# Two projections and a recurrence: tile order, early weight splits, half the taps on GpSimd, another order of masks

**Profiler page.** The page is one execution under the profiler, slowest core; times in us unless marked ns, Lnnn a source line. Parts: engine busy times, 40 slices in busy tenths (PEclk is TensorE's granted clock), DMA queues, the critical chain, the costliest instruction groups (busy, mean ns, idle before and its releaser), DMA issues. The chain is left out here.

```text
span 975.1 us, 25570 instructions; the slowest of 8 cores (960.5 to 975.1 us)
## 1 busy us (share of the span) xinstructions
PE 850.0 (87%) x11084; PEld 797.8 (82%) x11084; DVE 559.9 (57%) x1080; ACT 348.0 (36%) x794; POOL 178.8 (18%) x203
## 2 busy tenths in 40 slices
PE   4898875789999974598999997499999879999997
PEld 4797874689999952588888896499999879989996
DVE  4866874926987669366657764622220146743376
ACT  6467654622323146333333322140000240331165
POOL 0000010002214234655546620010000010000000
PEclk9999988769999888588979999699999999999999
DMA  9645401064667100100000000998887868978992
GB/s 254 183 131 151 128 24 67 10 177 121 198 183 225 59 24 1 39 4 4 4 4 5 4 5 3 310 358 287 291 263 269 309 182 237 347 253 295 258 263 68
DMA packets 112691, 146.26 MB, mean 150 GB/s; under 512 B 4738, under 2 KB 87426, under 8 KB 112580
## 3 DMA queue, kind: packets, MB, share of 16 engines
q1 hardware_dynamic: 112580, 144.63, 48.3%
HBM read 144.08 MB, written 0.52 MB: 148 GB/s over the span
## 5 line engine op out<-in xcount | busy, mean ns | idle before, releaser
L2527 PE MATMUL be_ps<-be_x,be_raw 128*128 128x130 f32 (+2 forms) x1792 | 205.0, 276 | 4.3 <-ACT be_x L2649 3.9
L2527 PEld LDWEIGHTS be_ps<-be_x,be_raw 128*128 128x128 f32 x1792 | 203.5, 192 | 5.5 <-issue 3.3
L245 PE MATMUL gp_acc<-xn_hi,wg_high 128*128 128x390 f32 (+1 forms) x216 | 54.9, 340 | 25.0 <-DVE wg_low L232 10.7
L1223 POOL TENSOR_TENSOR mixer<-rp_edge 128x256 f32<-128x256 f32 (+1 forms) x22 | 32.2, 1480 | 178.7 <-DVE rp_edge L258 178.7
L245 PEld LDWEIGHTS gp_acc<-xn_hi,wg_high 128*128 128x128 f32 x216 | 39.4, 204 | 29.5 <-DVE wg_low L232 10.7
L245 PE MATMUL rp_acc<-xn_hi,wr_high 128*128 128x390 f32 (+1 forms) x256 | 61.0, 330 | 0.0
L2689 ACT ACTIVATE be_gate<-be_gate_in 128x130 f32<-128x130 f32 (+1 forms) x44 | 15.7, 357 | 123.5 <-DVE be_gate_in L2846 123.4
L245 PE MATMUL rp_acc<-xn_lo,wr_high 128*128 128x390 f32 (+1 forms) x256 | 59.5, 325 | 0.0
L245 PE MATMUL rp_acc<-xn_hi,wr_low 128*128 128x390 f32 (+1 forms) x256 | 59.1, 323 | 0.0
L1839 PE MATMUL rw_ps<-rw_mx,rw_xt 64*64 64x32 f32 x1280 | 46.6, 222 | 6.4 <-DVE rw_mx L2130 5.3
L245 PE MATMUL gp_acc<-xn_lo,wg_high 128*128 128x390 f32 (+1 forms) x216 | 52.2, 327 | 0.0
(11 more groups left out here) (358 smaller groups left out, 1774.7 us busy)
## 6 DMA issues: line engine op xcount, KB each, us to landing
be_raw<-in_ffn_gate SPq DMA_DIRECT2D x44, 512.0 KB, 5.7
be_raw<-in_ffn_up SPq DMA_DIRECT2D x44, 512.0 KB, 6.1
be_raw<-in_ffn_down SPq DMA_DIRECT2D x38, 512.0 KB, 7.1
ada<-in_ada SPq DMA_DIRECT2D x32, 512.0 KB, 5.5
be_raw<-in_conv_in SPq DMA_DIRECT2D x24, 512.0 KB, 5.3
rows<-in_ada SPq DMA_DIRECT2D x16, 512.0 KB, 7.1
wr_raw<-in_w_rwkv SPq DMA_DIRECT2D x14, 512.0 KB, 5.8
wg_raw<-in_w_gla SPq DMA_DIRECT2D x13, 512.0 KB, 8.4
```

Source lines behind the costliest of these rows:

```text
L245: mm = pe.matmul(acc[:, s % 2, b, 0:(last - first) * HB], part[:, s % 2, k], x[:, k, first * HB:last * HB], start=(k == 0 and part is self ...
L1223: ins = pool.tensor_tensor(out_of(s, first, last), x[:, first:last, 0:BLK], x[:, first:last, 2:HB], ALU.add)
L2527: mm = pe.matmul(bank(n, columns), raw[:, piece % R, at * P:(at + 1) * P], x_of(k), start=(k == 0), stop=(k == len(tiles) - 1))
```

**Starting point.**

- median of 3 runs: 977.01 us (976.02 to 977.12)
- profiled execution, its own time: 976.9 us
- its span, slowest core (core 6): 975.1 us (cores 960.5 to 975.1 us)
- TensorE busy: 850.0 us, 87%
- VectorE busy: 559.9 us, 57%
- ScalarE busy: 348.0 us, 36%
- GpSimd busy: 178.8 us, 18%
- granted TensorE clock, core 6: 0.921 of full

**Reference program.**

```python
xn = rms_norm(h, norm_mix_pre[i])
z = xn @ w_in[i]                       # both projections, from one weight matrix
z_rwkv, z_gla = z[..., :RWKV_IN_WIDTH], z[..., RWKV_IN_WIDTH:]
...
# GLA: a 3-tap centred convolution over tokens, then silu; decays; a scan over chunks
qkv = jax.nn.silu(centred_dwconv(qkv, conv_w))
log_a = jax.nn.log_sigmoid(jnp.einsum('btdr,drc->btdc', a_lo, a_up) + a_b) / GLA_GATE_TEMP
...
# RWKV: for each token, in both directions
sa = jnp.einsum('bhij,bhj->bhi', S, -kk_t)
S = S * w_t[:, :, None, :] + sa[..., None] * b_t[:, :, None, :] + v_t[..., None] * k_t[:, :, None, :]
...
# the second block's modulation
mod = jax.nn.silu(c) @ ada_w[i] + ada_b[i]
```

**Patch.**

- The order of the GLA tiles becomes 0, 1, 2, 3, 7, 4, 8, 5, 6, 9, 10, 11, 12: tile 6 comes before tile 9. `LAST_FULL` is the place of tile 6 in that order, now 8.
- From step 9 on, ScalarE and VectorE split the weights of tiles 11 and 12 one step earlier than before.
- For tile 6 alone the weighing of the token after is done on GpSimd.
- The exponential of the suffix sums moves from step 9 to step 10 on ScalarE, and the multiplication of the keys by it from GpSimd to VectorE's step 12.
- The pieces of the modulation sums are spread differently over the GLA tiles (16 in all, as before), and the reductions of the last two groups (4 and 5) move behind the last tile of the RWKV projection.
- In the recurrence VectorE masks a level before it copies out the next block's scores, not after.

```diff
@@ -38,7 +38,7 @@
 TOK = BLK + HALO
 NT_G, NT_R = 13, 14
 FULL_G, FULL_R = 7, 9
-ORDER_G = [0, 1, 2, 3, 7, 4, 8, 5, 9, 6, 10, 11, 12]
+ORDER_G = [0, 1, 2, 3, 7, 4, 8, 5, 6, 9, 10, 11, 12]
 ORDER_R = [0, 1, 2, 3, 4, 9, 5, 10, 6, 11, 7, 8, 12, 13]
 DECAY = float(np.exp(-0.5))
 LEVELS = [1, 2, 4, 8, 16, 32, 64]
@@ -298,6 +298,7 @@
 
         SQUARE_AT = list(range(7)) + [1]
         CONVS = [n for n in range(NT_G) if 1 <= ORDER_G[n] < 9]
+        LAST_FULL = CONVS[-1]
         GATES = [n for n in range(NT_G) if ORDER_G[n] >= 9]
         sums_of_rest = acc[:, 0, 2, WB * HB:WB * HB + rest]
 
@@ -380,6 +381,8 @@
                 for b in blocks(n):
                     ins = act.activation(blend_of(n)[:, b], x[:, b, 0:BLK], ACT.Copy, scale=taps[:, t - 1, 0, b:b + 1])
                 ins.then_inc(before_made, 1)
+                if n == LAST_FULL:
+                    return
                 if nth:
                     act.wait_ge(blended, nth)
                 for b in blocks(n):
@@ -424,7 +427,10 @@
                 act.activation(by_token[:, at:at + src.shape[-1]], src, ACT.Sqrt, bias=eps(core, EPS_RMS), scale=1.0 / D
                                ).then_inc(rooted, 1)
             for s in range(2, NT_G + 3):
-                w.split_high(act, s + 1)
+                if s <= LAST_FULL + 1:
+                    w.split_high(act, s + 1)
+                if s > LAST_FULL:
+                    w.split_high(act, s + 2)
                 if s == 2:
                     act.wait_ge(around, 1)
                     act.wait_ge(share_made, 2)
@@ -444,7 +450,7 @@
                     act.activation(sizes[:, :, :], sizes[:, :, :], ACT.Exp, scale=-1.0).then_inc(exp_made, 1)
                     act.wait_ge(exp_made, 1)
                     act.activation(sizes[:, :, :], sizes[:, :, :], ACT.Ln, bias=1.0).then_inc(log_made, 1)
-                if s == 9:
+                if s == 10:
                     act.wait_ge(suffix, 1)
                     act.activation(to_end, to_end, ACT.Exp, scale=1 / 16).then_inc(suffix_exp, 1)
 
@@ -453,10 +459,13 @@
             pool.wait_ge(drained, 1)
             x = with_halo(0)
             pool.tensor_tensor(in_blocks(lora[:, :]), x[:, :, 0:BLK], x[:, :, 2:HB], ALU.add).then_inc(around, 1)
-            pool.wait_ge(suffix_exp, 1)
-            pool.wait_ge(shaped, 2)
-            pool.tensor_tensor(zs[:, 0:2], zs[:, 0:2], to_end, ALU.mult).then_inc(k_scaled, 1)
-            pool.wait_ge(k_scaled, 1)
+            pool.wait_ge(loaded, LOADS)
+            pool.wait_ge(drained, LAST_FULL + 1)
+            pool.wait_ge(blended, convs_before(LAST_FULL))
+            x, t = with_halo(LAST_FULL), ORDER_G[LAST_FULL]
+            for b in blocks(LAST_FULL):
+                ins = pool.tensor_scalar(after[:, b], x[:, b, 2:HB], taps[:, t - 1, 1, b:b + 1], None, ALU.mult)
+            ins.then_inc(after_made, 1)
 
         @block.vector
         def _(dve):
@@ -541,7 +550,7 @@
             dve.wait_ge(recip, 2)
             dve.wait_ge(share_made, 2)
             for s in range(1, NT_G + 2):
-                if s >= 2:
+                if 2 <= s != LAST_FULL + 2:
                     w.split_low(dve, s + 1)
                 if s - 1 < NT_G:
                     drain(s - 1)
@@ -550,6 +559,8 @@
                     mix_first()
                 if s - 2 in CONVS:
                     conv(s - 2)
+                if s == LAST_FULL + 1:
+                    w.split_low(dve, s + 2)
                 if 3 <= s < 5:
                     least_of(2 * s - 6)
                 if s < NT_G:
@@ -573,6 +584,9 @@
                     dve.tensor_scalar(zw[:, 0:2], zw[:, 0:2], 0.125, None, ALU.mult).then_inc(q_scaled, 1)
                 if 8 <= s < 12:
                     window_sum(s - 8)
+                if s == 12:
+                    dve.wait_ge(suffix_exp, 1)
+                    dve.tensor_tensor(zs[:, 0:2], zs[:, 0:2], to_end, ALU.mult).then_inc(k_scaled, 1)
 
         @block.tensor
         def _(pe):
@@ -1036,10 +1050,10 @@
 
 
 
-    BESIDE_ATTENTION, BESIDE_RWKV = [2] + [1] * 3 + [2, 2] + [1] * 7, [2, 3, 3, 3, 3, 2, 3, 2, 3, 2, 3, 3, 0, 0]
+    BESIDE_ATTENTION, BESIDE_RWKV = [2, 1, 1, 1, 2, 3, 0, 2, 2, 1, 1, 0, 0], [2, 3, 3, 3, 3, 2, 3, 2, 3, 2, 3, 3, 0, 0]
     EARLY, EARLY_SLOTS, LATE_SLOTS = sum(BESIDE_ATTENTION), 3, 5
     ENDS = np.cumsum([0] + BESIDE_ATTENTION + BESIDE_RWKV).tolist()
-    GROUPS = 6
+    GROUPS, LAST = 6, (4, 5)
 
     def __init__(self, core, ctx, dram_ada, c, mod, rows):
 
@@ -1099,7 +1113,7 @@
     def products_after(self, pe, beside):
 
         for m in self.pieces(beside):
-            if m % KD == KD - 1:
+            if m % KD == KD - 1 and m // KD not in self.LAST:
                 self.product(pe, m // KD)
 
     def take(self, dve):
@@ -1306,7 +1320,8 @@
                     modulation.products_after(pe, NT_G + s - 1)
                 if 6 <= s < 6 + HEAD_PAIRS:
                     key_norms(s - 6)
-            modulation.products_after(pe, NT_G + NT_R - 1)
+            for g in modulation.LAST:
+                modulation.product(pe, g)
 
 
 def rwkv_prepare(core, decay_in, lora, zk, cum, kk, b, dram, norms, lora_w, lora_a):
@@ -2177,6 +2192,8 @@
                 for n in levels:
                     if has_levels:
                         masks_of(t, n)
+                    if f is not None and n > 1:
+                        front_out(f, ("beta0", "beta1", "kappa0", "kappa1")[n - 2])
                     if f is not None and n == 5:
                         front_x(f)
                     if s is not None and n >= 4:
@@ -2185,8 +2202,6 @@
                         inverse_of(t, n)
                     if s is not None and n < 4:
                         state_part(s, n)
-                    if f is not None and n < 5:
-                        front_out(f, ("beta0", "beta1", "kappa0", "kappa1")[n - 1])
                 if s is None:
                     return
                 state_out(s, 1)
```

**Effect.** The edit saved 1.3% of the run time.

The changed kernel takes 965.51 us (median of 4 executions, 962.63 to 1017.92) against 977.07 us of the kernel before beside it: 11.6 us less by the medians, ratio 0.987, 95% interval 0.9838 to 0.9902. In some executions of any of these kernels, the one of 1017.92 us among them, one die runs at a lower clock and the time is some per cent longer; the ratios and comparisons of this document leave these executions out. The profiled execution took 962.6 us and its slowest core 960.8 us, against 975.1 us.

A forecast was written before the change was run, and what follows sets the result against it. TensorE was taken to bound the first projection except its end, which VectorE bounds. Gains of 5, 1.7 and 3 us sum to 9.7 us, less 1 us given back: 968.3 us, range 962.5 to 974.5.

The forecast's parts named there:

- the give-back: Whole kernel: 1 us of the gain lost to a lower TensorE clock where gaps close and to GpSimd disturbing VectorE.
- GLA projection, predicted 5 us: First projection: one tile boundary goes, another loses about 2.9 us and some 1 us more; 5 us gained.
- the step that VectorE and not TensorE ends the stage: First projection's end: VectorE has about 18 us of operations behind the last full tile, ending near 143 us instead of 149.
- The way to 980 us: Strongest opposite case: GpSimd's eight slow multiplications hold VectorE, the last convolution comes late, masks' order delays transposes; slower 0.06.
- Moved reductions, predicted 1.7 us: Second projection: two groups of modulation products go to the tail, one holding TensorE 1.84 us; 1.7 us gained.
- one of the two pays: Second projection: since the tail is VectorE's, only one of two moved groups of modulation products gains time, 1.7 us.
- Recurrence, predicted 3 us: Recurrence: masks no longer queue behind a 0.4 us copy of the next block's scores; 3 us counted of 5.3 us waits.

**Why the prediction was right, and which of its sizes were wrong.**

**The total.** 968.3 us was predicted, 9.7 us of gain less 1 us given back; 965.5 us was measured, 11.6 us of gain. The main cause of the measured outcome is the recurrence's new order, in which VectorE masks a level before it copies out the next block's scores. With this order alone the kernel before went from 975.8 to 964.9 us, the mean span of its cores from 968.5 to 958.7 us over 23 and 10 executions whose ranges don't touch; with the order undone in the changed kernel the profiled time went from 963.5 to 970.4 us. The other two parts are the moved reductions (4.5 us of the RWKV projection) and the end of the GLA projection (3.1 us there and 1.6 us in the stage behind it). The direction was right. That the total is within 3 us of the forecast is partly luck: one gain was put too high, two at half or less, one stage's at nothing, and the give-back had the wrong sign.

**GLA projection, predicted 5 us: 3.1 us in the stage and 1.6 us behind it.** The boundaries were read rightly: the wait of 3.50 us, made by the exponential on ScalarE and a pair of splits drawn out to 4.16 us by GpSimd's key product, is gone, and the pair takes 1.27 us. The Trainium skill, SBUF — State Buffer, section "SBUF: two separate sides", says that VectorE and GpSimd share one pair of ports, held by whichever instruction came first, for its whole length, when a VectorE instruction has two SBUF inputs and the GpSimd instruction reads SBUF. The trace agrees for this pair: 4.16 us beside GpSimd's two-input product, 1.30 us without it. What failed is the step that VectorE and not TensorE ends the stage, near 143 us, for which the prediction added up some 18 us of VectorE's operations. On the slowest core VectorE waited 3.08 us for TensorE's last tile, and the next stage began at 145.67 us. The prediction gave GpSimd's half of the taps only a share in 1 us of general give-back. They took 7.55 us for eight operations, where ScalarE needs 2.44 us. VectorE's sum waited 2.89 us for them; and the last tile, after 3.97 us of idleness, ran at 0.50 to 0.68 of the clock. With the taps back on ScalarE and nothing else changed the stage is 5.6 us shorter (130.2 us) and the kernel takes 954.96 us. The way to 980 us that the prediction named, that slow multiplications hold up the last convolution, was thus true in its outcome and too large in its price: the taps cost 5.6 us and left a gain of 3.1 us in the stage. Its mechanism was the wrong way round. They did not hold VectorE "as the key product did": VectorE's sum of two inputs, begun while one of them ran, took its usual 1.27 us, and VectorE was held only by waiting for the result. It was GpSimd that was slow beside VectorE: 0.73 to 1.59 us an operation while VectorE worked, 0.60 us as soon as it stood still. The port rule above, by which the first to come holds the ports, would have had VectorE wait too; the measurement decides here. That the ports are what slows GpSimd is not shown.

**The stage behind it, predicted nothing: 1.6 us.** On six of eight cores before, its first matmul came after an idle time of 2.1 to 3.7 us (3.66 us on the slowest) and the stage took 14.1 to 15.3 us; on the two where that idle time was 1.2 us it took 12.9 us. After the change it is 1.22 us and 12.8 to 12.9 us on every core: same work, full clock. The prediction priced the waits inside the GLA projection and not the one at its end.

**Moved reductions, predicted 1.7 us: 4.5 us.** Two groups of modulation products went to the stage's end, and "one of the two pays" was right: the chain on VectorE from the split for the last tile to the stage's end is 11.3 us before and after, so the reduction just ahead of that tile was free. The mis-sized term is the other one. 1.7 us stood for its 1.84 us on TensorE; the clock behind it was left out. In the kernel before, this reduction of 16 one-column products stands straight ahead of 16 two-column products, and behind the two the granted clock falls to 0.53 and 0.61 over 8 us (core 7), with TensorE busy all the time. Single groups of 16 narrow products, this one of two columns included once the reduction is gone, were never followed by a fall. Time at the lower clock in that part of the stage was 5.5 us a core before and 0.0 us in all five kernels with the reduction moved: 1.84 + 5.5 / 2 = 4.6 us. On the eight cores that had the pair and no fall the stage took 141.6 to 141.8 us against 140.1 us without the pair, close to the predicted 1.7 us.

**Recurrence, predicted 3 us: 6.5 us, and 6.9 us as the mean of four kernels against four.** The mechanism was right as far as it went: the wait for masks fell from 5.3 to 0.4 us, that for the last level's copies from 3.2 to 1.0 us. The net idle time fell by less, 1.9 us in the first 192 us of the stage, as other waits grew; the prediction's 3 us of 5.3 us was near that. What was missing is again the clock: 30.9 us at the lower level instead of 40.8 us on average, worth 4.9 us, with single profiles as far apart as 24.6 and 38.9 us in the new order. The transposes, which by the prediction might be delayed behind the moved copies, are hardly late: in the changed kernel TensorE waits for them 0.2 to 0.6 us a core.

**Give-back, predicted 1 us, to a lower clock as the gaps close and to GpSimd disturbing VectorE.** The clock went the other way. The mean granted clock over the span, averaged over the cores, was 0.922 before and is 0.928 after (0.902 and 0.922 in the recurrence): with fewer gaps it stood higher. The Trainium skill, TensorE: Matmul & The Clock Gate, section "What's actually happening", says that the array stands at 1.2 GHz by default and that activity releases it to 2.4 GHz. By that a closed gap helps, and the gaps here agree: 12.9 us against 15.0 us for the same stage. The fall behind the pair of narrow groups came with no idle time; the runs show when it comes, not why. VectorE's operations beside GpSimd's taps kept their times within 0.1 us, so the second half of the term was nothing; the cost of the taps was the wait.

**Left open.** That the order shortens the recurrence is shown; that the short waits for masks are what brings the clock down there is argued, from eight profiles whose times at the lower clock touch; no run varied the waits by themselves. Of the 8 to 9 us that putting the taps back gained, 3 us are tied to nothing. Why the clock fell behind the pair of narrow groups on 16 of 24 cores and not on the others is not known. Of the GLA projection, the tile order, the moved exponential and the moved key product were not tried one by one.

**What to carry to other kernels.**

Price a wait or a run of narrow products on TensorE twice: by its own length in the timeline, and by the stretch at the lower granted clock that stands behind it, half of which is lost. Take the granted clock of short stretches around each gap before summing up; here it was worth as much as the waits themselves. Where two groups of narrow products stand back to back, see whether one of them can go elsewhere. Before handing part of a chain to GpSimd, look at what it takes per operation, and beside what: here 0.60 us with VectorE still, up to 1.59 us beside it, against 0.31 us on ScalarE. Then look at who waits for the last one, for the wait can also bring down the clock of the engine at the end of the chain.

**What the runs showed of the hardware.**

- Two groups of 16 narrow matmuls in a row (one and two columns, 3.6 to 5 us with their weight loads) inside a run of full tiles were followed by the lower granted clock, for up to 6.8 us, in 80 of 88 cases over eight profiles, though TensorE was never idle; single groups of 16 (1.84 to 2.25 us) in none of 232.
- The same stage of work took 12.9 us after 1.2 us of idle time and 14.1 to 15.3 us after 2.1 to 3.7 us.
- The recurrence, with the same instructions in the same order, varied between 196.7 and 210.1 us from core to core of one execution, at granted clocks of 0.96 and 0.88 in the stage.
- GpSimd multiplications of 128 x 128 by a scalar took 0.60 us each while VectorE stood still and 0.73 to 1.59 us beside VectorE's operations. VectorE's operations beside them kept their times within 0.1 us (a scan 0.77 us instead of 0.68 us), unlike its splits beside GpSimd's two-input product (4.16 us instead of 1.30 us).
